# A decoder trunk's inverse roots: ScalarE's logarithm-and-exponential table set loaded by name, once per passage

**Profile.** The page is one execution under the profiler, slowest core; times in us unless marked ns, Lnnn a source line. Parts: engine busy times, 40 slices in busy tenths (PEclk is TensorE's granted clock), DMA queues, the critical chain, the costliest instruction groups (busy, mean ns, idle before and its releaser), DMA issues. The chain is left out here.

```text
span 1750.5 us, 33723 instructions
## 1 busy us (share of the span) xinstructions
PE 1584.0 (90%) x13100; PEld 1274.7 (73%) x13100; DVE 782.7 (45%) x1341; ACT 621.7 (36%) x1111; POOL 599.0 (34%) x458
## 2 busy tenths in 40 slices
PE   5989967988879889999999988999967999999997
PEld 4668855656657667888888876877755788888886
DVE  2643145455555346644442244354355554443323
ACT  4433222323323344333332144435435433333222
POOL 3023200101110325655553325323142665555330
PEclk9999976989989898999999998999989999999999
DMA  9623046211112421333343222333221133334311
GB/s 214 158 73 95 27 130 236 76 49 49 48 48 73 121 61 37 109 96 95 96 128 100 77 59 60 118 102 118 94 66 56 58 99 96 96 100 118 98 39 52
DMA packets 227444, 158.62 MB, mean 91 GB/s; under 512 B 12810, under 2 KB 221354, under 8 KB 227010
## 3 DMA queue, kind: packets, MB, share of 16 engines
q1 hardware_dynamic: 225484, 151.48, 29.4%
q0 software_dynamic: 1856, 5.70, 1.5%
HBM read 146.46 MB, written 19.02 MB: 95 GB/s over the span
## 5 line engine op out<-in xcount | busy, mean ns | idle before, releaser
L282 POOL TENSOR_TENSOR wlo<-wst,whi 128x1024 bf16<-128x1024 f32 (+1 forms) x180 | 417.3, 2322 | 517.9 <-ACT whi L271 517.9
L298 PE MATMUL ps<-hhi,whi 128*128 128x272 f16 x1760 | 493.0, 280 | 21.4 <-PEq L184 21.4
L299 PE MATMUL ps<-hlo,whi 128*128 128x272 bf16 x1760 | 493.0, 280 | 0.0
L300 PE MATMUL ps<-hhi,wlo 128*128 128x272 f16 x1760 | 493.0, 280 | 0.0
L271 ACT CAST whi<-wst 128x1024 f16<-128x1024 f32 (+1 forms) x180 | 197.3, 1103 | 190.0 <-PE ps L300 179.4
L298 PEld LDWEIGHTS ps<-hhi,whi 128*128 128x128 f16 x1760 | 172.8, 98 | 56.0 <-issue 22.7
L299 PEld LDWEIGHTS ps<-hlo,whi 128*128 128x128 f16 x1760 | 172.7, 98 | 34.3
L298 PE MATMUL ps<-g_hi,whi 128*128 128x272 f16 x704 | 196.5, 279 | 0.0
L299 PE MATMUL ps<-g_lo,whi 128*128 128x272 bf16 x704 | 196.5, 279 | 0.0
L300 PE MATMUL ps<-g_hi,wlo 128*128 128x272 f16 x704 | 196.5, 279 | 0.0
L300 PEld LDWEIGHTS ps<-hhi,wlo 128*128 128x128 bf16 x1760 | 172.8, 98 | 32.5
(11 more groups left out here) (410 smaller groups left out, 2604.5 us busy)
## 6 DMA issues: line engine op xcount, KB each, us to landing
wst<-in_ffn_w_up SPq DMA_DIRECT2D x88, 512.0 KB, 3.7
wst<-in_ffn_w_down SPq DMA_DIRECT2D x32, 704.0 KB, 4.7
wst<-in_gla_w_in SPq DMA_DIRECT2D x24, 512.0 KB, 3.7
wst<-in_nsa_w_in SPq DMA_DIRECT2D x20, 512.0 KB, 3.5
out_win_s<-in_state_win_kv SPq DMA_DIRECT2D x8, 1016.0 KB, 17.0
chunks<-in_cache_nsa_kv SPq DMA_DIRECT2D x16, 256.0 KB, 25.9
chunks<-in_cache_nsa_kv POOLq DMA_DIRECT2D x16, 256.0 KB, 21.5
wst<-in_cache_nsa_kv SPq DMA_DIRECT2D x32, 128.0 KB, 2.2
```

What stands on the lines that cost most here:

```text
L282: pool.tensor_tensor(core.wlo[:, k, 0:w], core.wst[:, k, 0:w], core.whi[:, k, 0:w], ALU.subtract).then_inc(core.w_lo, 1)
L298: pe.matmul(out, a_hi, b_hi, start=start and j == 0, stop=False)
L299: pe.matmul(out, a_hi, b_lo, start=False, stop=False)
L300: last = pe.matmul(out, a_lo, b_hi, start=False, stop=stop and j == n - 1)
```

**Timings so far.**

| | before |
|---|---|
| time, median of 3 runs | 1754.53 us (1754.51 to 1754.65) |
| span of the profiled execution | 1750.5 us |
| TensorE busy | 1584.0 us (90%) |
| VectorE busy | 782.7 us (45%) |
| ScalarE busy | 621.7 us (36%) |
| GpSimd busy | 599.0 us (34%) |

**Reference program.**

```python
def _rmsnorm(x, g):
    ...
    return (y * g.astype(jnp.float32)).astype(x.dtype)   # y = x / sqrt(mean(x*x) + NORM_EPS)

def _trunk(x, pos, ...):
    for i in range(DEPTH):
        g = norm_gain[i]
        h = _rmsnorm(x, g[0])
        if i % 2 == 0:
            out, rows, wb = _nsa_mixer(h, ...)
        else:
            out, s = _gla_mixer(h, ...)
        x = x + _rmsnorm(out, g[1])
        h = _rmsnorm(x, g[2])
        out, fb = _conv_ffn(h, ...)
        x = x + _rmsnorm(out, g[3])

def _gla_mixer(h, ...):
    ...
    log_a = heads(jax.nn.log_sigmoid(gz.astype(jnp.float32)) / GLA_GATE_TEMP, dk)
    o, s = _gla_recurrence(q, k, v, log_a, s0.astype(jnp.float32))
    o = _rmsnorm(o.transpose(0, 2, 1, 3), norm_g) * jax.nn.silu(r.astype(jnp.float32)).reshape(b, t, nh, dv)
```

**Change tried.** Every `preload_act_table(ACT.Ln)` (the load of a set that holds the logarithm) becomes `preload_act_table_set` of one set by name, which holds both the logarithm and the exponential. In a tail only the load at its start stays. Three named loads are put into the GLA stage: at its start, after the first run of SiLU gates, and after the last SiLU.

```diff
+LOG_EXP = "natural_log_exp_and_others"
...
-                act.preload_act_table(ACT.Ln)
+                act.preload_act_table_set(LOG_EXP)
                 act.wait_ge(var, 1)
                 act.activation(root[:, :], root[:, :], ACT.Ln).then_inc(log, 1)
...
     cast = lambda k: cast_hi(core, act, y.seg, i, k, y.first)
-    act.preload_act_table(ACT.Ln)
+    act.preload_act_table_set(LOG_EXP)
     for j in range(y.per):
         tail_square(core, y, act, 0, j)
     log_variance(core, y, act, 0, 0)
     root_from_log(core, y, act, 0, 0)
-    act.preload_act_table(ACT.Ln)
     cast(0)
...
     if y.pre is not None:
-        act.preload_act_table(ACT.Ln)
         cast(3)
...
     late_heads(core, act)
+    act.preload_act_table_set(LOG_EXP)
     act.wait_ge(g.small_in, 64)
...
         cast(m)
+    act.preload_act_table_set(LOG_EXP)
     decay(0)
     decay(1)
...
                 act.activation(g.r[:, 7, COLS[half]], ps[:, bank, 0:HALF], ACT.Silu).then_inc(g.r_taken, 1)
+            act.preload_act_table_set(LOG_EXP)
         if not last:
```

**After the run.** New time over old: 0.9924, so faster.

| | before | after |
|---|---|---|
| time, median | 1754.59 us (1754.51 to 1755.96, 4 runs) | 1742.42 us (1738.88 to 1744.56, 4 runs) |
| span of the profiled execution | 1750.5 us | 1742.9 us |
| ScalarE busy | 621.7 us | 590.4 us |
| table loads | 39 | 13 |

The kernel is 12.2 us faster: the ratio is 0.9924, 95% interval 0.9911 to 0.9937. The profiled execution of after is the longest of its four.

A forecast was written before the change was run, and what follows sets the result against it. Loads were taken to cost only where TensorE waits for the serial chain in the tails: 11.5 us there, 1.3 us at the last GLA head, about half a load at the first norm; about 13 us, so 1741.5 us (1736.5 to 1747).

The forecast's parts named there:

- 26 loads less, 1.283 us each: Whole kernel: about 26 table loads go, some 33 us of ScalarE, but only those on TensorE's serial chain count.
- Three loads each in the two short tails, two in the FFN tail between the layers, one in the last: Four tails: nine loads on the chain between variance and scaling, 9 x 1.28 = 11.5 us saved.
- the first two roots: Tail of GLA's output: loads of 1.26 and 1.25 us between logarithm and exponential on the chain; attention's output counted alike.
- the third root: Pre-norm's second half in the tail of GLA's output: a 1.28 us load on the chain; attention's output counted alike.
- the first load was hidden: FFN tail between the layers: first root lies beneath a longer second half of matmuls, so only two loads count.
- The last GLA head 1.3 us, the first norm half of a load: Last GLA head: load ahead of casts the next stage awaits, 1.3 us; kernel's first norm: like load, about half exposed.
- Slower, if named loads spared none of the automatic ones: Rival: switches stay, GLA gets three loads more, 3.8 us, about 1758 us; slower by over 0.2% given 0.02.

**Why the prediction came out as it did.**

**The main cause.** The kernel became 12 us faster because the eleven table loads between a logarithm and its exponential in the four tails are gone. With two loads put back at each of these places, and all else as changed, the kernel took 1766.5 us, where the changed kernel beside it took 1740.8 us: 25.7 us for 22 loads. With one load at each place it took 1752.3 us, in a comparison on another chip in which the kernel before took 0.5 us more; that is 9.9 us above the changed kernel's first median and 11.5 us above its second. With the change in the tails alone the kernel is 11.3 us faster than before; with the change everywhere else it is 1.4 us faster. In the profiles six of the eleven shorten the tails by 8.0 us themselves; most of the rest came from dense matmuls at a higher granted clock behind them.

**What bounds the kernel.** The prediction said that ScalarE's loads cost only where TensorE waits for the serial chain of variance, root and scaling. It holds. ScalarE's busy time fell by 31.3 us, the time by 12.2. Seven loads of 1.28 us put back right after the roots, off that chain, changed neither the ratio (0.9922 against 0.9924) nor the tails (239.7 against 239.3 us).

**26 loads less, 1.283 us each.** About 26 were predicted, and it holds: 39 loads became 13. The Trainium skill, "ScalarE: Activation LUTs", section "What ACT_TABLE_LOAD costs", puts a load at about 1283 ns whatever the set, which the traces agree with; it adds about 1380 ns for a drain at every switch of sets, which no run here shows. In the last tail the exponential began 1.75 us after the logarithm (1734.68 to 1736.43) and begins 0.47 us after it now (1728.34 to 1728.81), a difference of one bare load. The same page, section "Table sets: the hidden batching unit", names the set that holds both functions; the missing loads agree with it.

**Three loads each in the two short tails, two in the FFN tail between the layers, one in the last.** The prediction counted nine loads at 1.28 us each, 11.5 us; the four tails fell by 14.1 us in the first pair of profiles. The number is close, but three of the nine saved next to nothing, and a term that the prediction did not have took their place. This is how the tail of GLA's output splits: to VectorE's first scaling of the second half (behind the first two roots); from there to the last matmul of the next FFN that waits for the first half's pre-norm (beside the third root); and the dense matmuls behind it. Each line has the bounds and length, the busy time of TensorE, its weight loads, VectorE, ScalarE and GpSimd, then the granted clock of TensorE (1.00 is 2.4 GHz), the DMA share and GB/s. First before, then changed:

```profile
1305.04:1344.66 39.62, 33.90 (x249) 26.61 (x246) 18.16 (x30) 17.92 (x32) 9.34 (x5) 1.00 0.23 67
1344.66:1359.25 14.59, 8.76 (x30) 4.67 (x30) 13.64 (x26) 10.47 (x21) 7.41 (x7) 0.74 0.12 37
1359.25:1372.04 12.79, 12.78 (x86) 9.73 (x86) 6.35 (x8) 3.34 (x8) 8.22 (x11) 0.76 0.01 1
...
1304.22:1341.19 36.97, 33.36 (x249) 26.63 (x246) 18.21 (x30) 14.19 (x29) 8.88 (x5) 1.00 0.24 71
1341.19:1355.84 14.65, 8.96 (x30) 5.62 (x31) 13.48 (x26) 8.20 (x19) 6.67 (x7) 0.77 0.13 38
1355.84:1365.70 9.86, 9.86 (x86) 8.33 (x86) 6.35 (x8) 3.34 (x8) 8.23 (x11) 1.00 0.01 2
```

The first two roots held as counted. The stretch up to that scaling fell by 2.65 us in each short tail (two loads), 1.43 us in the FFN tail between the layers and 1.28 us in the last (one each): 8.0 us for six loads. In the two FFN tails the first load was hidden, as said; between the layers VectorE waited 1.7 us there for the second half's matmuls before the change, more than one load.

The step that failed is the third root of the three tails that have a pre-norm: a full load was counted at each, 3.8 us together. The second stretch went from 14.60 to 15.00 us in the tail of attention's output, from 16.50 to 15.89 us in the FFN tail (to the first matmuls of GLA) and from 14.59 to 14.65 us in GLA's: 0.2 us less together, and 1.8 us less than with one load put back at each place. The load had stood on the chain, but other paths are nearly as long. These are VectorE's scalings for the pre-norm in GLA's tail, before and changed:

```profile
1354.42 2.62 DVE L1875 SCALAR_TENSOR_TENSOR h_buffers<-xT,gains,rstd 128x272 f32<-128x272 f32 x4
1357.90 7.70 DVE L1875 SCALAR_TENSOR_TENSOR h_buffers<-xT,gains,rstd 128x272 f32<-128x272 f32 x9 [0.86 <-POOL hlo L1988]
...
1351.73 0.44 DVE L1848 TENSOR_SCALAR rstd<-ps 128x272 f32<-128x272 f32 x1 [1.17 <-PE ps L1820]
1352.09 10.10 DVE L1876 SCALAR_TENSOR_TENSOR h_buffers<-xT,gains,rstd 128x272 f32<-128x272 f32 x13
```

Without the load VectorE runs its 13 scalings in a row, 1.1 us shorter from first to last; but they stand behind its variance in program order, and that waited 1.17 us for TensorE's sums of x squared. Of these sums 14 took 6.1 us here and 5.0 us in the kernel with the change in the tails alone; there the second stretch of GLA's tail took 14.24 us, so even with the faster sums the third load is worth at most 0.4 us.

The dense matmuls behind gave the rest, and the prediction had no term for them. The last line of each split is the same matmuls, with TensorE busy throughout: 12.79 us at a granted clock of 0.76 before, 9.86 us at 1.00 now, and 11.23 us at 0.87 with one load back at each place. The same matmuls in attention's output and in the FFN tail, before and changed:

```profile
669.12:690.05 20.93, 20.93 (x168) 17.11 (x169) 10.27 (x11) 6.48 (x15) 11.16 (x14) 0.92 0.00 1
1065.42:1075.05 9.63, 9.63 (x72) 7.55 (x73) 4.43 (x6) 2.51 (x6) 6.31 (x8) 0.85 0.01 2
...
672.83:692.18 19.35, 19.35 (x167) 16.35 (x168) 10.27 (x11) 6.47 (x15) 11.16 (x14) 1.00 0.00 1
1065.52:1073.74 8.22, 8.22 (x71) 6.94 (x72) 5.30 (x7) 2.93 (x7) 6.53 (x8) 1.00 0.01 2
```

That is 5.9 us in this pair of profiles, and 2.1 us against the kernel with one load back at each place. The shorter waits were followed by less time at the lower clock; which of the missing loads brings that, no run separates.

**The last GLA head 1.3 us, the first norm half of a load.** The prediction counted one load ahead of the next stage at the last GLA head, and half a load in the kernel's first norm. At the GLA head the mechanism holds: the wait ahead of the next stage's first matmul fell from 14.26 to 12.98 us. But in both profiles of the change it was undone just ahead of it, where the eight matmuls that sum the head's squares took 3.71 and 3.67 us instead of 2.10; in the first of them, from the start of these sums to the next stage took 0.3 us longer, not 1.3 us less. Against the kernel with the change in the tails alone, where the sums took 3.67 us too, the whole GLA stretch is 2.2 us shorter (230.48 against 232.70 us). Together with the first norm, the part outside the tails measured 1.4 us (0.2 to 3.5 by the interval) instead of the 1.9 predicted.

**Slower, if named loads spared none of the automatic ones.** Not seen: no load but the named ones stands ahead of a logarithm or an exponential in the profile after.

**The sum.** Predicted 1741.5 us (1736.5 to 1747), measured 1742.42 and, measured again, 1740.82 us. That it came out so close is partly luck: 3.8 us were counted for the third roots, of which 0.2 us came in the first pair of profiles, and 5.9 us at a higher clock were not counted. In the same pair the stretch ahead of the first tail took 6.0 us more, which no term foresaw either.

**What to carry to other kernels.**

Where logarithm and exponential follow each other, load the one set that holds both by name, and look for the load between them on the chain: six there cost 8.0 us, 1.3 us each, while seven put back right after the roots cost nothing that could be measured. A load on the chain is worth its full time only if no other path is as long: at the third root of the three tails with a pre-norm, VectorE's scalings and TensorE's sums took nearly as long without it. The shorter waits here were also followed by a higher granted clock: the dense matmuls behind the tails gave 2.1 to 5.9 us. A named load of the set that is already there is not skipped when other work stands between: put back seven times, it took 1283 ns each time.

**What was not expected of the hardware.**

The granted clock differs at the same instructions from one execution to the next: ahead of the first tail the changed kernel took 625.03 us at 0.89 in its first profile and 622.27 us at 0.90 in its second. In this stretch, where the kernels differ by one load at most, the eight profiles took 619.1 to 625.0 us; the two FFN stretches, where TensorE is busy throughout at a clock of 1.00, took 318.97 and 329.05 us within 0.01 us in all of them. Those 6 us are about as much as the runs of one kernel spread (1751.0 to 1758.4 us for the kernel before in the later comparisons), and half of what the change is worth; that the one makes the other is likely, but the runs without a profile do not show it. The mean granted clock of that stretch was 0.92 in the shortest and 0.89 in the longest. What starts a stretch at the lower clock was not tried.
